# Out-projection in the value and score banks, a three-tile last block, and transposes on TensorE

### Which function is being tuned?

```python
rq, rk, rv, rg, sq, sk, sv = in_proj(x, pos, w_in)         # one projection, rotary on rq, rk, sq, sk
o_ret, s_fin = retention_prompt(rq, rk, rv)                # 4 heads, chunks of 64
mix = concatenate([retention_out(o_ret, rg, ret_gn_w),     # GroupNorm, swish gate
                   swa_prompt(sq, sk, sv, swa_sinks)])     # windowed attention with sinks
x = layer_norm(ALPHA * x + mix @ w_out, ln1_w, ln1_b)
h = square(relu(x @ w_up))
y = layer_norm(ALPHA * x + h @ w_down, ln2_w, ln2_b)
```

### What was edited?

The output projection of all but the last two steps writes bank 1 (values) and the score bank, no longer banks 0 and 1, and the waits move with it. The sample's queries and keys, and the attention weights, values and gated outputs of the last steps, are transposed on TensorE and copied out of the bank by VectorE; the two last output projections both come after the second up-projection. The fourth block has four tiles and the fifth three. The last up-projection comes behind the down-projection of unit 18, and the LayerNorm of the last units is dealt out anew: the last tile is centred, weighted, scaled and biased on VectorE alone. SyncE issues the attention output's transposes ahead of the input's, and both of the attention weights' ahead of the queries'.

```diff
-BLK = [[0, 1, 2], [3, 4, 5], [6, 7, 8], [9, 10, 11], [12, 13, 14, 15]]
-BCOL = [416, 384, 384, 384, 512]
+BLK = [[0, 1, 2], [3, 4, 5], [6, 7, 8], [9, 10, 11, 12], [13, 14, 15]]
+BCOL = [416, 384, 384, 512, 384]
...
-for _u in range(2, NU):
+for _u in range(2, NU - 1):
     UNIT_SEQ += [("up", _u), ("down", _u - 1)]
-UNIT_SEQ.append(("down", NU - 1))
+UNIT_SEQ += [("down", NU - 2), ("up", NU - 1), ("down", NU - 1)]
...
+        TR = {"qk": 1, "P0": 2, "P1": 3, "o15": 4, "mix": 5, "o16": 6}
+
+        def n_qkT(s):
+            return 16 * (s // 2) if s % 2 == 0 else 16 * (s // 2 + 1)
...
+        def op_bank(s, hf):
+
+            return (1, B_SC)[hf] if s < NS - 2 else hf
...
             def proj_sq(s):
                 pe.wait_ge(d_xT[s % 2], 16 * (s // 2 + 1))
+                if s >= 1:
+                    pe.wait_ge(v_rk, s)
+                proj(s, "sq")
+
+            def proj_skv(s):
                 if s >= 3:
                     pe.wait_ge(v_oadd, 2 * (s - 3) + 1)
-                if s >= 1:
-                    pe.wait_ge(v_rk, s)
-                proj(s, "sq")
-
-            def proj_skv(s):
-                if s >= 3:
-                    pe.wait_ge(v_oadd, 2 * (s - 3) + 2)
                 if s >= 1:
                     pe.wait_ge(a_v, s)
...
+                if s == 0:
+                    pe.wait_ge(v_tr, TR["qk"])
+                else:
+                    pe.wait_ge(d_qkT[p], n_qkT(s))
                 if s >= 1:
                     pe.wait_ge(v_S, n_kv(s - 1))
+                if s >= 2:
+                    pe.wait_ge(v_oadd, 2 * (s - 2) + 2)
...
             def out_proj(s):
                 R, p = rows_of(tile_of(s)), s % 2
-                pe.wait_ge(d_mr[p], 16 * (s // 2 + 1))
+                if s < NS - 1:
+                    pe.wait_ge(d_mr[p], 16 * (s // 2 + 1))
+                else:
+                    pe.wait_ge(v_tr, TR["mix"])
                 if s == 0:
                     pe.wait_ge(a_wo, 8)
                     pe.wait_ge(g_os, 1)
+                elif s >= NS - 2:
+                    pe.wait_ge(v_tr, TR["o%d" % s])
                 else:
                     pe.wait_ge(d_ms[p], n_ms(s))
                 for hf in range(2):
-                    if hf == 0 and s + 2 < NS:
-                        pe.wait_ge(v_rk, s + 3)
-                    elif hf == 1 and s + 2 < NS:
+                    if s < NS - 2 and hf == 0:
                         pe.wait_ge(a_v, s + 3)
-                    elif s >= 1:
+                    elif s < NS - 2:
+                        pe.wait_ge(v_S, n_kv(s + 1))
+                    elif s == NS - 2 and hf == 0:
+                        pe.wait_ge(v_rk, NS)
+                    elif s == NS - 2:
+                        pe.wait_ge(a_v, NS)
+                        pe.wait_ge(v_oadd, 2 * (s - 1) + 1)
+                    else:
                         pe.wait_ge(v_oadd, 2 * (s - 1) + hf + 1)
                     for kc in range(8):
                         if kc < 4:
@@ -545,9 +573,34 @@
                         else:
                             o = ((kc - 4) % 2) * 256 + ((kc - 4) // 2) * 128
                             lhsT = swaT[p][:, o:o + 128]
-                        ins = pe.matmul(PB[hf][0:R, :], lhsT=lhsT, rhs=Wo[:, kc, hf * 512:(hf + 1) * 512],
+                        ins = pe.matmul(PB[op_bank(s, hf)][0:R, :], lhsT=lhsT, rhs=Wo[:, kc, hf * 512:(hf + 1) * 512],
                                         start=(kc == 0), stop=(kc == 7))
                     ins.then_inc(p_op, 1)
...
+            def transposes(bank, src, R, nb):
+
+                for j in range(nb):
+                    ins = pe.transpose(PBb[bank][:, j * R:(j + 1) * R], src[0:R, j * 128:(j + 1) * 128], ident[0:R, 0:R])
+                ins.then_inc(p_tr, 1)
+
+            def qk_first():
+                pe.wait_ge(d_id, 16)
+                pe.wait_ge(g_k, 1)
+                transposes(B_SC, qk_tm[0], 64, 8)
+
+            def P_last(cc):
+                pe.wait_ge(a_ex, chunk_index(NS - 1, 1) + 1)
+                transposes(B_SWA[cc], P[cc], 128, 6)
+
+            def o_last(s):
+                pe.wait_ge(v_pvn, s + 1)
+                pe.wait_ge(v_tr, TR["P0"] if s == NS - 2 else TR["mix"])
+                transposes(B_SWA[0] if s == NS - 2 else B_SWA[1], o_sb, 128, 4)
+
+            def mix_last():
+                pe.wait_ge(g_mix, NS)
+                pe.wait_ge(v_tr, TR["P1"])
+                transposes(B_SWA[1], mix_tm, 128, 4)
...
             mlp_up(0, range(0, 4))
             swa_values(NS - 2)
+            P_last(0)
+            P_last(1)
             mlp_up(0, range(4, 8))
-            out_proj(NS - 2)
+            o_last(NS - 2)
+            mix_last()
             mlp_up(1, range(0, 4))
             swa_values(NS - 1)
             mlp_up(1, range(4, 8))
+            out_proj(NS - 2)
+            o_last(NS - 1)
             out_proj(NS - 1)
...
-                    if u >= 17 and fc % 2 == 1 and fc // 2 < len(parts(u - 2)):
+                    if u in (17, 18) and fc % 2 == 1 and fc // 2 < len(parts(u - 2)):
                         y_normalise(u - 2, fc // 2)
-            for u in (NU - 2, NU - 1):
-                for ti in range(len(parts(u))):
-                    y_normalise(u, ti)
+                    if u == NU - 1 and fc % 2 == 1:
+                        y_normalise(NU - 2, fc // 2)
+                if u == NU - 2:
+                    for ti in range(len(parts(NU - 3))):
+                        y_normalise(NU - 3, ti)
+            for ti in range(2):
+                y_normalise(NU - 1, ti)
...
+            def qk_copy():
+                dve.wait_ge(p_tr, TR["qk"])
+                dve.tensor_copy(qkT[0][:, :, 0:64], PBb[B_SC][:, 0:512].rearrange("p (b q) -> p b q", b=8)).then_inc(v_tr, 1)
...
+            def P_copy(cc):
+                dve.wait_ge(p_tr, TR["P%d" % cc])
+                dve.tensor_copy(PT[cc][:, :, :], PBb[B_SWA[cc]][:, 0:768].rearrange("p (b q) -> p b q", b=6)).then_inc(v_tr, 1)
...
+            def o_copy(s):
+                dve.wait_ge(p_tr, TR["o%d" % s])
+                dve.wait_ge(p_op, 2 * (s - 1))
+                bank = B_SWA[0] if s == NS - 2 else B_SWA[1]
+                dve.tensor_copy(swaT[s % 2][:, :].rearrange("p (r f q) -> p f r q", r=2, f=4),
+                                PBb[bank][:, 0:512].rearrange("p (f r q) -> p f r q", f=4, r=2)).then_inc(v_tr, 1)
...
-                    TT(ysl, ysl, PB[hf][0:R, :], op=ALU.add).then_inc(v_oadd, 1)
+                    TT(ysl, ysl, PB[op_bank(s, hf)][0:R, :], op=ALU.add).then_inc(v_oadd, 1)
...
+            def y_centre_weight(u, ti):
+
+                t = parts(u)[ti]
+                dve.wait_ge(v_st2, y_index(t) + 1)
+                dve.wait_ge(d_ln2, 32)
+                dve.scalar_tensor_tensor(yacc[:, t, :], yacc[:, t, :], lmv4[:, ti, 0:1], lnw_b[:, :], op0=ALU.subtract,
+                                         op1=ALU.mult).then_inc(v_w2, 1)
+                n_w2[0] += 1
+                dve.wait_ge(v_w2, n_w2[0])
+
+            def y_scale_bias(u, ti):
+                t = parts(u)[ti]
+                dve.wait_ge(g_e2, n_rstd)
+                dve.scalar_tensor_tensor(yacc[:, t, :], yacc[:, t, :], lrs4[:, ti:ti + 1], lnb_b[:, :], op0=ALU.mult,
+                                         op1=ALU.add).then_inc(v_y, 1)
...
-            for s in (NS - 2, NS - 1):
-                values_normalise(s)
-                residual(s)
+            values_normalise(NS - 2)
+            P_copy(0)
+            P_copy(1)
+            o_copy(NS - 2)
+            mix_copy()
+            values_normalise(NS - 1)
+            residual(NS - 2)
+            o_copy(NS - 1)
+            residual(NS - 1)
...
-                if kind == "up":
-                    if u >= 17:
-                        for ti in range(len(parts(u - 2))):
-                            y_weight(u - 2, ti)
-                            y_bias(u - 2, ti)
-                elif u < NU - 1:
+                if kind == "up" and u in (17, 18):
+                    for ti in range(len(parts(u - 2))):
+                        y_weight(u - 2, ti)
+                        y_bias(u - 2, ti)
+                if kind == "up" and u == NU - 1:
+                    for ti in range(len(parts(NU - 2))):
+                        y_weight(NU - 2, ti)
+                        y_bias(NU - 2, ti)
+                if kind == "down" and u < NU - 1:
                     for ti in range(len(parts(u))):
                         y_add(u, ti)
                         if u >= 15:
                             y_stats(u, ti)
-            for ti in range(4):
-                y_add(NU - 1, ti)
-                y_stats(NU - 1, ti)
-                if ti < 3:
-                    dve.wait_ge(g_w2, ti + 1)
-                    y_bias(NU - 2, ti)
-            for ti in range(4):
-                if ti < 2:
-                    dve.wait_ge(g_w2, 4 + ti)
-                else:
-                    y_weight(NU - 1, ti)
```

(137 more changed lines are left out.)

7 lines of the change are left out of this document (1 added, 6 removed).

### Where does the old version spend its time?

One profiled execution on the slowest core, in us unless ns is written; L12 is line 12 of the kernel. 1 busy time (PEld: TensorE's weight loads), 2 busy tenths in 40 slices (PEclk: granted clock), 3 DMA queues, 4 the chain that ended last, 5 costly groups with the idle time before them and its releaser, 6 DMA issues.

```text
span 905.1 us, 14220 instructions; the slowest of 8 cores (891.4 to 905.1 us)
## 1 busy us (share of the span) xinstructions
PE 751.2 (83%) x4207; PEld 369.3 (41%) x4272; DVE 402.5 (44%) x949; ACT 269.4 (30%) x592; POOL 429.3 (47%) x507
## 2 busy tenths in 40 slices
PE   1358589888989986759969999999999999988980
PEld 0123244344444443324434454544545444444430
DVE  0124487778888875413101122111221112477786
ACT  0122645545555443313231111211111111133312
POOL 6222357755775777522634333433234332265644
PEclk9677799999999998779979999999999999999996
DMA  9999764477566559472197314510055200021113
GB/s 116 160 225 194 134 128 97 106 127 143 122 130 144 104 88 110 68 106 53 36 113 118 50 17 56 90 25 2 2 68 73 44 1 1 1 77 70 47 47 139
DMA packets 149658, 77.70 MB, mean 86 GB/s; under 512 B 111632, under 2 KB 139312, under 8 KB 149584
## 3 DMA queue, kind: packets, MB, share of 16 engines
q1 hardware_dynamic: 120080, 49.33, 26.8%
q0 software_dynamic: 29504, 27.46, 21.2%
HBM read 64.10 MB, written 9.47 MB: 81 GB/s over the span
## 4 chain that ended last, share of the span: by engine, by line
PE 57%; DMA 10%; DVE 9%; issue 8%; POOL 6%; SPq 6%; ACT 2%; DVEq 0%; POOLq 0%; ACTq 0%
PE pb L593 23%; PE pb L575 22%; PE pb L389 7%; PE pb L548 3%; DMA swaT<-o_sb 3%; DMA yacc<-ck 2%; DMA qkT<-qk_tm 2%; POOL yacc L1164 1%; DMA skT<-sqk_tm 1%; POOL qk_tm L1124 1%; DVE on L977 1%; DMA x1T<-x1bf 1%; DVE yacc L1038 1%; DVE lst L1026 1%; SPq L1443 1%
## 5 line engine op out<-in xcount | busy, mean ns | idle before, releaser
L1311 POOL TENSOR_TENSOR hT<-hr 128x384 bf16<-128x384 bf16 (+2 forms) x160 | 156.5, 984 | 262.5 <-ACT hr L762 252.0
L389 PE MATMUL pb<-WA,xT 128*128 128x512 bf16 (+3 forms) x785 | 186.8, 385 | 63.2 <-DMA WA<-w_in 22.6
L575 PE MATMUL pb<-x1T,WA 128*128 128x384 bf16 (+2 forms) x1114 | 208.6, 347 | 17.1 <-ACT hr L762 15.4
L762 ACT ACTIVATE hr<-pb 128x384 bf16<-128x384 f32 (+2 forms) x160 | 82.1, 516 | 354.0 <-PE pb L575 340.6
L1017 DVE TENSOR_TENSOR yacc<-yacc,pb 128x512 f32<-128x512 f32 (+1 forms) x102 | 69.4, 686 | 199.4 <-PE pb L593 199.3
L575 PEld LDWEIGHTS pb<-x1T,WA 128*128 128x128 bf16 x1120 | 110.7, 100 | 112.6 <-issue 28.7
L389 PEld LDWEIGHTS pb<-WA,xT 128*128 128x128 bf16 (+1 forms) x816 | 79.2, 104 | 148.0 <-issue 87.1
L593 PE MATMUL pb<-WB,hT 128*128 128x512 bf16 (+1 forms) x533 | 119.4, 383 | 4.1 <-DVE yacc L1017 3.5
L593 PE MATMUL pb<-WA,hT 128*128 128x512 bf16 (+1 forms) x532 | 117.5, 379 | 0.6
L593 PEld LDWEIGHTS pb<-WB,hT 128*128 128x128 bf16 (+1 forms) x544 | 53.3, 99 | 69.1 <-issue 7.5
L593 PEld LDWEIGHTS pb<-WA,hT 128*128 128x128 bf16 (+1 forms) x544 | 53.1, 98 | 64.0 <-issue 1.0
(11 more groups left out here) (127 smaller groups left out, 740.6 us busy)
## 6 DMA issues: line engine op xcount, KB each, us to landing
yacc<-xp SPq DMA_DIRECT2D x16, 512.0 KB, 4.9
y_p<-yacc SPq DMA_DIRECT2D x16, 512.0 KB, 2.6
WA<-w_up POOLq DMA_DIRECT2D x14, 512.0 KB, 8.2
WA<-w_in POOLq DMA_DIRECT2D x5, 1024.0 KB, 29.5
WA<-w_down POOLq DMA_DIRECT2D x8, 512.0 KB, 6.5
WB<-w_down POOLq DMA_DIRECT2D x8, 512.0 KB, 5.3
yacc<-w_out POOLq DMA_DIRECT2D x1, 2048.0 KB, 39.4
yacc<-w_out POOLq DMA_DIRECT2D x2, 1024.0 KB, 47.2
```

Source lines behind the costliest of these rows:

```text
L389: ins = pe.matmul(PB[BANK[name]][0:R, 0:c1 - c0], lhsT=xT[s % 2][:, kc, 0:R], rhs=w_in_sb(name)[:, kc, :], start=(kc == 0), stop=(kc == 7))
L575: ins = pe.matmul(PB[up_bank(fc)][:, 0:ncol], lhsT=wup(bi, fc // 2)[:, kc, fc % 2 * 128:fc % 2 * 128 + 128], rhs=x1T[b][:, kc, :], start=( ...
L762: act.activation(hr[n % 2][:, 0:ncol], PB[up_bank(fc)][:, 0:ncol], AF.Relu).then_inc(a_hr, 1)
L1311: TT(hT[u % 2][:, fc, 0:ncol], hr[n % 2][:, 0:ncol], hr[n % 2][:, 0:ncol], op=ALU.mult).then_inc(g_hT, 1)
```

### How fast was the old version?

| what | us |
|---|---|
| median of 3 runs | 908.99 (905.84 to 911.33) |
| the profiled execution, its own time | 906.63 |
| its span on the slowest core | 905.1 |
| TensorE busy, matmuls | 751.2 (83%) |
| GpSimd busy | 429.3 (47%) |
| VectorE busy | 402.5 (44%) |
| ScalarE busy | 269.4 (30%) |

### Did it help?

Faster: a run takes 1.6% less time than it did.

The changed kernel takes 893.58 us (median of 4 runs, 891.28 to 894.97) against 908.68 us for the kernel before in the same runs: ratio 0.984, 95% interval 0.9806 to 0.9875. It is faster by 15 us, where 26 were forecast; the time lies in the range given. Medians and ratios leave out runs in which the cores of one die were slower at a lower clock. Each experiment's ratio is to the kernel before as it ran beside it; the changed kernel's own comes from another session, so differences of a few thousandths between ratios say little.

The account below looks back on a forecast made before the run. TensorE's path was taken to bound the kernel: its waits in the loop, and from the MLP on its stalls and what follows its last matmul. 8 + 4 + 6 + 11 - 3 = 26 us off 909.0 gave 883, range 872 to 896.

Parts of the forecast that it names:

- 8 us in the loop: Token-mixer loop: output projection in value and score banks hides the residual add, 12 waits, 19.0 us; 8 us won in all.
- 4 at the start: Sample's queries and keys transposed: 6.3 of 8.5 us go to TensorE and a VectorE copy; 4 counted, scaled out-projection weights follow.
- 6 between loop and MLP: Between loop and MLP: a 10.2 us wait for a transposing DMA goes, VectorE work takes about 4, 6 remain.
- 11 in the tail: After TensorE's last matmul: 21 us of serial add, statistics, scaling and bias become about 10 with three tiles, giving 11.
- 3 for the last up-projection: Last up-projection: GpSimd's queue has three LayerNorm weights ahead of its squares; 3 us charged.
- a wait for ScalarE's values: Loop: output projection's first half needs ScalarE's value scaling done; about 1 us of each 1.6 comes back.
- The other side: Whole kernel: last units wait some 12 us for GpSimd's squares, loop and transpose gains lost, about 915 us; slower 0.03.

### Why was the prediction right in direction and range, and 11 us too large?

The forecast was 883 us, range 872 to 896, by a sum of 8 us in the loop, 4 at the start, 6 between loop and MLP, 11 in the tail, less 3 for the last up-projection. The kernel went from 908.7 to 893.6 us.

**Main cause.** TensorE lost idle time at two places, and the end got shorter. Averaged over the cores, the stage between the first up-projection and the first down-projection fell from 44.2 to 37.2 us, the time after the last matmul from 22.3 to 16.0 (2.4 of which went back as stalls in the last units), and the loop from 266.0 to 261.5. Each was undone alone: with the old tail and blocks put back the kernel took 900.1 us, with the old banks 895.9, with both the old transposes and the old place of the loads at the loop's end 903.2, against 893.6 for the whole change. These losses add up to 18 us where 15 were gained, so the parts are not independent to the last us, or the sessions differ by that much.

**Between loop and MLP: right size, half the mechanism.** The forecast gave 6 us to the transposes of the last two steps on TensorE: a wait of 10.2 us gone, 4 of it back for what VectorE does ahead of the last projection. The stage gained 7.0, and the wait for VectorE's copy was 3.0 us on every core. But with those transposes back on DMA the stage stayed at 37.4 us, and with only the first w_down loads back in their old place at 36.4; with both back it was 44.1. What cost the 7 us was the meeting of the transposes with 2 MB of weight loads, and the change removed it twice. The forecast overlooked that the diff also moves the loads into the last loop step. In the kernel before the transposes of the attention output were issued at 383.86 among the loads, and TensorE could go on only at 396.96. The Trainium skill ("DMA: Bandwidth & Descriptors", section "Queues, rings and completion order") says that each DMA engine takes the queues that have work in turn, a packet at a time. No run here shows the turns; the trace agrees in so far as these transposes, issued beside the loads, were of use only after 13.1 us, where the median one of that kernel's attention output landed after 3.2.

**The tail: mechanism right, term mis-sized.** Forecast: 21 us of serial work fall to 10. Measured: 22.3 to 16.0. On the slowest core 15.6 us follow the last matmul: 2.6 in which VectorE still waits for GpSimd's weight of an earlier tile and adds its bias, 3.0 of add and statistics, 3.3 until GpSimd has its power and the small operations done, 2.4 for the last weight, 1.2 for the bias and 3.0 until the end. The forecast counted neither the first item nor the small operations. The charge for the last up-projection, 3 us, was right in size: the last units took 2.4 us longer. Its reason was half right. GpSimd's squares did come late, but the three LayerNorm weights that the forecast put ahead of them were done; GpSimd then stood idle for 8.9 us, on every core, for VectorE's last statistic of the four-tile block, which its order also puts ahead.

**The loop: mechanism right, term too large.** Waits of 19.0 us for the residual add were to give 8 us, the rest coming back as a wait for ScalarE's values. The wait for the add is gone, and the loop got 4.5 us shorter. Part of the shortfall is the clock: two cores ran some 115 us of the loop at a granted clock of 0.81, and the other six alone got 6.0 us shorter (266.1 to 260.1). On these six 18.4 us of wait for the add went, and about 13 came back: 4.6 for ScalarE's values, 3.6 more for the transposed attention weights, 2.7 more for ScalarE's copy of the window's values, 2.0 more for the transposed queries and keys. What was mis-sized is the step from a removed wait to a shorter loop: the forecast looked for the return at one place, and it came at four. With the old banks put back alone the loop was 3.5 us longer, though 20.8 us of waits for the add returned on the slowest core.

The order of SyncE's queue, which the forecast did not price, decides here: with the queries' transpose between the two of the attention weights again, and the new banks kept, the loop took 270.1 us, more than the 266.0 before the change, and the time was 904.2 us. With the old banks and the new order it took 265.0. So neither the banks nor the order gave the gain by itself, though the kernel before differs in more than these two. Why the loop is not shorter still stays open. Two loads taken off SyncE's queue lengthened it to 272.3 us, with the attention weights' transposes landing later beside them; x's transpose ahead left it at 265.0, where six cores ran at the lower clock.

**The start: forecast 4, measured none.** With the first transpose on DMA again the kernel took 890.9 us. TensorE's wait of 6.3 us for it was removed by GpSimd's new order alone (the rotary work for the sample's queries and keys ahead of its copy of the sample keys), and TensorE then waited 5 to 12 us, on every core, for the transposed x of step 2, which only one core had done before, for 1.05 us. The stage still ends in a wait of 7.2 to 8.7 us on every core for ScalarE's scaled output weights, for which the forecast had taken off 2.3. The step that failed was counting a wait as time won: the 6.3 us were worth nothing, since TensorE waits for x next. Whether x or the scaled weights set the stage, and why that x lands later than before, 26.4 us after its issue on the slowest core, was not tried.

**The other side.** Slower, at 915 us, by a stall of 12 us in the last up-projection and lost gains in the loop: the longest stall there was 3.9 us on two cores and 5.6 on the other six, and the loop kept part of its gain.

### What carries over to other kernels?

A wait that stands in the profile is worth, when it is removed, only what the next wait leaves; ask for each what the engine needs next and when that was issued. Where one queue issues transposes in order, the order in which the transposes of a step pass through it can decide the length of the step: one swap was worth 8.6 us of the loop here. Ask of a moved load, too, which transpose it now runs beside. And look in a diff for a moved load: it can be the second cure of a collision, and then undoing either one shows nothing.

### What was not expected of the hardware?

Two cores of the changed kernel ran the middle of the loop at a lower granted clock. Busy time of core 0 and of core 2 in three stretches (span, busy us and instructions of each engine, the granted clock, DMA share, GB/s):

```profile
90.00:130.00 40.00, 32.79 (x185) 15.25 (x184) 23.54 (x72) 22.25 (x49) 19.27 (x27) 0.73 0.49 89
130.00:230.00 100.00, 99.52 (x622) 47.16 (x621) 79.54 (x242) 53.15 (x135) 63.66 (x76) 0.82 0.63 121
230.00:330.00 100.00, 91.44 (x673) 44.78 (x672) 81.89 (x252) 51.72 (x134) 68.58 (x83) 0.98 0.71 123
...
130.00:230.00 100.00, 89.33 (x638) 44.54 (x643) 81.57 (x252) 55.59 (x139) 67.67 (x81) 0.98 0.61 125
```

The first three are core 0, the last is core 2. At 0.82 TensorE is busy throughout, and a step takes 18.0 us in the median, 17.0 on core 2; these two cores had loops of 265.3 and 265.8 us, the other six 260.1 on average. 0.82 of 2.4 GHz lies between the two levels of 1.2 and 2.4 GHz. Before it TensorE had been busy 32.8 of 40 us at 0.73. In the profiled runs of the kernel before and of the old banks no core was below 0.97 in that stretch; with x's transpose first in SyncE's order six cores were. Other runs of the kernel before had cores at a mean clock of 0.91 too, so the change is not shown to be the reason. The Trainium skill ("TensorE: Matmul & The Clock Gate", Part 1) names a third state of 13/16 of the clock, 0.81, that a peak-current limit imposes on a whole die. The level agrees with core 0, at 0.81 from 130 to 220 us; the reach does not show here, since two of a die's four cores had it and the other two 0.98. Each core's times count from its own first instruction, so the rows do not prove that they cover the same moment.

Moving two loads of a step from SyncE's queue to ScalarE's, with not a byte more to move, made the loop 10.8 us longer. The loads were then issued beside the attention weights' transposes, whose median time to land went from 3.2 to 4.9 us on the slowest cores, and TensorE's waits for them in the loop from 7.1 to 21.8 us in the mean.
